# Loading rows and states one block at a time in a hybrid decoder layer

### What is the reference?

```python
def mixer_block(xn, ...):
    sc_b, sc_c, sc_x, z, xbc, dt_raw, q, gates = jnp.split(xn @ w_in, splits, axis=-1)
    ...
    y_a = (sc_b * conv_u) @ w_sc_out
    ...
    y_ssd, ssm_new = ssd_fn(xs, dt, a, bm, cm, ssm_s0)   # state per sample in, new state out
    ...
    y_b = group_rmsnorm(y_ssd, ssm_norm_w, SSM_GROUPS) @ w_ssm_out
    ...
    merged = g_a * y_a + g_b * y_b + g_c * y_c
    return merged @ w_merge_o, (sc_new, ssm_conv_new, ssm_new)

# in the layer, for the prompt and then for the samples
xp = xp + h
xp = xp + swiglu(rmsnorm(xp, norm_ffn_w[l]), w_ffn_gate[l], w_ffn_up[l], w_ffn_down[l])
y_prompt = rmsnorm(xp, norm_final_w)
```

### What does the change do?

The three loads of residual rows ahead of branch B's blocks are issued one each after blocks 1, 3 and 5; the fourth stays. The two states loaded after block 1 are loaded after blocks 1 and 4; the third stays. The four blocks of next-tile rows, issued at the merge's first step, are issued at feed-forward blocks 1, 4, 7 and 10.

```diff
--- before.py
+++ after.py
@@ -278,7 +278,6 @@
             o += final_norm(t - 1)[7 + (c == 12):8 + (c == 12)]
     o += [("cv", t, 22), ("cv", t, 23)]
     o += [s if s[0] in ("s_z", "s_zs", "s_yn", "s_cv", "s_cs", "s_tok", "s_sv") else (s[0], t) + s[1:] for s in scan_order(t)]
-    o.append(("ldx", t, 0))
     if t == NT - 1:
         o.append(("pout",))
     for blk in range(8):
@@ -287,9 +286,11 @@
             o.append(("s_ob", blk))
         if t == 1 and blk in (2, 5):
             o.append(("s_p", {2: 1, 5: 2}[blk]))
-        if t in (1, 2) and blk == 1:
-            o.append(("s_w", t, 0))
-    o.append(("ldx", t, 1))
+        if t in (1, 2) and blk in (1, 4):
+            o.append(("s_w", t, {1: 0, 4: 2}[blk]))
+        if blk in (1, 3, 5):
+            o.append(("ldx", t, blk // 2))
+    o.append(("ldx", t, 3))
     if t in (1, 2):
         o.append(("s_w", t, 1))
     if t == NT - 1:
@@ -2046,20 +2047,13 @@
                 u = NSB * (step[1] - 1) + step[2]
                 pool.wait_ge(S("s_kv"), u)
                 load_kv(u + 2)
-            elif kind == "s_w" and step[2] == 0:
-                t = step[1]
-                pool.wait_ge(S("pj_mm"), (t + 1) * 16)
-                for i in range(3):
-                    b = 8 * (t - 1) + i
-                    if st_slot(b) < 2:
-                        load_state(b)
             elif kind == "s_w":
-                t = step[1]
-                pool.wait_ge(S("mT"), (t + 1) * 8)
-                for i in range(3):
-                    b = 8 * (t - 1) + i
-                    if st_slot(b) == 2:
-                        load_state(b)
+                t, part = step[1:]
+                if part == 1:
+                    pool.wait_ge(S("mT"), (t + 1) * 8)
+                else:
+                    pool.wait_ge(S("pj_mm"), (t + 1) * 16)
+                load_state(8 * (t - 1) + {0: 0, 2: 1, 1: 2}[part])
             elif kind == "s_t":
                 b = step[1]
                 pool.wait_ge(S("s_st"), b * 4 + 4)
@@ -2157,12 +2151,9 @@
                 sp.wait_ge(S("nxm"), max(NORM_NO[("mix", t, 3)], NORM_NO[("mem", 0, 1)]) + 1)
                 sp.wait_ge(S("BY_mm"), (t + 1) * 32)
                 load_nrm(k)
-            if kind == "mg" and step[2:] == (0, 0):
-                t = step[1]
-                if t + 1 < NT:
-                    sp.wait_ge(S("mT"), (t + 1) * 8)
-                    for j in range(4):
-                        load_xn(t + 1, j)
+            if kind == "fg" and step[1] + 1 < NT and step[2] in (1, 4, 7, 10):
+                sp.wait_ge(S("mT"), (step[1] + 1) * 8)
+                load_xn(step[1] + 1, step[2] // 3)
             elif kind == "fg" and step[2] == 0:
                 next_nrm("ffn", step[1], "nxm", NORM_NO[("sffn", 0, 0) if step[1] == NT - 1 else ("ffn", step[1], 3)] + 1)
             elif kind == "dn" and step[2] == 0 and step[1] + 1 < NT:
@@ -2202,7 +2193,8 @@
                 sp.wait_ge(S("fin"), 4)
                 load(ident1, cst[:, 0, :], "hs_ld")
             elif kind == "ldx":
-                _, t, last = step
+                _, t, j = step
+                last = j == 3
                 if t == 0:
                     sp.wait_ge(S("s_sv"), 80)
                     sp.wait_ge(S("s_dve"), V_DVE["v"])
@@ -2214,8 +2206,7 @@
                     sp.wait_ge(S("fin"), 12)
                     if last:
                         sp.wait_ge(S("s_dve"), V_DVE["mT"])
-                for j in ((3,) if last else (0, 1, 2)):
-                    load_x(t, j)
+                load_x(t, j)
             elif kind == "s_w" and step[2] == 0:
                 t = step[1]
                 sp.wait_ge(S("pj_mm"), (t + 1) * 16)
```

### What did one profiled run look like?

One profiled execution on the slowest core, in us unless ns is written; L12 is line 12 of the kernel. 1 busy time (PEld: TensorE's weight loads), 2 busy tenths in 40 slices (PEclk: granted clock), 3 DMA queues, 4 the chain that ended last, 5 costly groups with the idle time before them and its releaser, 6 DMA issues.

```text
span 2001.8 us, 37874 instructions; the slowest of 8 cores (1961.4 to 2001.8 us)
## 1 busy us (share of the span) xinstructions
PE 1837.9 (92%) x12642; PEld 917.6 (46%) x12642; DVE 977.6 (49%) x2205; ACT 901.5 (45%) x2050; POOL 428.8 (21%) x570
## 2 busy tenths in 40 slices
PE   4989989868889999988999999988999999999998
PEld 2544544333344554434444454434444445554553
DVE  4446786122125687523425488723434468743212
ACT  4446664022326666413517576512435667631211
POOL 0013432000000344202320144302321053310000
PEclk9899999989999999999999999999999999999999
DMA  9697779999997987988985555587985433365653
GB/s 214 118 178 153 138 143 167 196 191 182 184 210 185 228 201 168 215 219 191 263 233 181 147 152 143 148 206 194 240 234 183 159 101 110 106 170 138 159 121 101
DMA packets 63180, 349.03 MB, mean 174 GB/s; under 512 B 7136, under 2 KB 8800, under 8 KB 36864
## 3 DMA queue, kind: packets, MB, share of 16 engines
q0 software_dynamic: 27968, 161.30, 45.4%
q1 hardware_dynamic: 35024, 185.31, 26.9%
HBM read 405.21 MB, written 69.56 MB: 237 GB/s over the span
## 4 chain that ended last, share of the span: by engine, by line
PE 70%; DMA 15%; DVE 5%; issue 5%; ACT 4%; DVEq 0%; POOL 0%; ACTq 0%; SPq 0%; POOLq 0%
PE ps L761 35%; DMA WR<-wpk 9%; PE ps L1066 6%; PE ps L998 5%; PE ps L860 4%; PE ps L1015 3%; DMA wsc<-WR 3%; DMA WR<-wsc 2%; PE ps L840 2%; PE ps L766 2%; PE ps L885 1%; PE ps L887 1%; PE ps L1027 1%; PE ps L938 1%; PE ps L852 1%
## 5 line engine op out<-in xcount | busy, mean ns | idle before, releaser
L761 PE MATMUL ps<-G,WR 128*128 128x512 bf16 (+1 forms) x4160 | 936.2, 375 | 60.8 <-DMA WR<-wpk 49.5
L761 PEld LDWEIGHTS ps<-G,WR 128*128 128x128 bf16 x4160 | 394.9, 99 | 495.4 <-issue 116.5
L1974 POOL DMA_DIRECT2D WR<-wpk x115 | 63.5, 553 | 884.3 <-PE ps L766 253.5
L1559 DVE SCALAR_TENSOR_TENSOR sA<-sA,ps 128x512 f32<-128x512 f32 x96 | 65.9, 686 | 242.7 <-PE ps L1015 151.3
L1553 DVE TENSOR_TENSOR HB<-sA,ps 128x512 bf16<-128x512 f32 x88 | 60.3, 687 | 238.0 <-PE ps L761 168.8
L1351 ACT ACTIVATE Ltt<-ps,nbi 128x128 bf16<-128x128 f32 x512 | 146.5, 375 | 53.3 <-PE ps L887 52.7
L1066 PE MATMUL ps<-WR,HB 128*128 128x512 bf16 x704 | 157.4, 384 | 6.6 <-DMA WR<-wpk 6.6
L1460 ACT ACTIVATE sA<-ps 128x512 f32<-128x512 f32 x88 | 52.3, 597 | 174.6 <-PE ps L761 174.5
L998 PE MATMUL ps<-G,WR 128*128 128x512 bf16 x512 | 120.9, 379 | 5.1 <-DVE G L1797 4.6
L860 PE MATMUL ps<-WR,G 128*128 128x512 bf16 x512 | 120.3, 383 | 5.3 <-DVE HB L1559 3.2
L1015 PE MATMUL ps<-YN,WR 128*128 128x512 bf16 x512 | 117.9, 384 | 0.0
(11 more groups left out here) (264 smaller groups left out, 2729.8 us busy)
## 6 DMA issues: line engine op xcount, KB each, us to landing
WR<-wpk POOLq DMA_DIRECT2D x73, 1024.0 KB, 11.7
WR<-wsc SPq DMA_DIRECT2D x71, 1024.0 KB, 6.3
wsc<-WR SPq DMA_DIRECT2D x27, 1024.0 KB, 11.5
WR<-wpk POOLq DMA_DIRECT2D x32, 768.0 KB, 10.1
WR<-wsc SPq DMA_DIRECT2D x32, 768.0 KB, 4.8
G<-st_ssmT POOLq DMA_DIRECT2D x12, 1024.0 KB, 13.0
sssmT<-G POOLq DMA_DIRECT2D x12, 1024.0 KB, 9.0
wsc<-WR SPq DMA_DIRECT2D x12, 768.0 KB, 8.1
```

The lines of the kernel that those rows point to most:

```text
L761: ins = pe.eng.matmul(bank[:, t0:t0 + cn], w3[:, k, c0:c0 + 128], G1[:, k, t0:t0 + cn], start=k == 0, stop=k == 7)
L1559: return dve.eng.scalar_tensor_tensor(out=out, in0=in0, scalar=scalar, in1=in1, op0=op0, op1=op1)
L1974: eng.dma_start(out=WR[i % NSLOT][:, 0:n], in_=src).then_inc(loaded(i)[0], 16)
```

### How long did it take before?

| what | value |
| --- | --- |
| time, median of 3 runs | 1990.96 us (1987.65 to 1994.3) |
| the profiled execution | 2003.37 us, span 2001.8 us on core 0 |
| spans of the 8 cores | 1961.4 to 2001.8 us |
| busy: TensorE, VectorE, ScalarE, GpSimd | 92%, 49%, 45%, 21% |
| TensorE waiting for weight slabs, tile 0, 344 to 585 us | 27.0 + 10.0 + 6.6 us |
| the same, tile 1, 845 to 945 us | 8.9 + 3.5 + 0.5 + 0.5 us |
| the same, tile 2, 1315 to 1415 us | 10.4 + 1.1 + 0.5 + 0.3 us |
| the same, tile 3, 1780 to 1862 us | 0.7 us |

### Faster or slower?

The changed kernel is slower: 2003.22 us, median of 22 runs (1993.89 to 2197.06), against 1993.48 us for the kernel before in the same runs (22, from 1984.94).

The account below looks back on a forecast made before the run. TensorE, busy 92% of the span, bounds the kernel. Of 28 us of slab waits and slow matmuls in tiles 1 and 2, 16 come off and 3 of new waits go on: 13 us less, 1978 us, range 1964 to 1992.

Parts of the forecast that it names:

- the gaps at the end of tile 1's merge: Tile 1, branch B and merge: slab waits of 3.47, 5.43 and 2.42 us plus slow matmuls, about 14 us.
- where 16 were put: Tiles 1 and 2, branch B and merge: 16 us taken off 28 us of slab waits and slow matmuls.
- the 2 MB would fit into the feed-forward of tiles 1 and 2: Feed-forward: next-tile rows need 9 us of transfers against some 9.6 us of spare share, so they fit, but tightly.
- 3 us of new waits: Allowance of 3 us for new waits, set against the 16 us taken off in tiles 1 and 2.
- The share of 0.89: Tile 1's feed-forward: transfer engines busy 0.89 of the time, TensorE 85.77 of 87 us, waiting for almost nothing.
- the merge was the crowded place: End of tile 1's merge: the slab ending the 5.43 us gap shared transfer engines with a state and 2 MB of rows.
- tile 0 could be counted at nothing: Tile 0: short of transfers throughout, 0.93 in its feed-forward, so no gain or loss was counted there.
- splitting residual rows and states would help branch B: Branch B: splitting the pair of 1 MB states ahead of a slab eases the 3.47 us gap, part of which only moves.
- The way to slower that was named: Full feed-forward, tiles 1 and 2: each of four pieces delays a slab 2.3 us, 18 us against 5 gained, 2004 us.

### Why was the prediction wrong?

The forecast was 13 us less, by giving back gaps in tiles 1 and 2; the kernel got some 9 us slower.

The main cause of the loss is the move of the next tile's rows, 2 MB a tile, out of the merge into the feed-forward. With only that move taken back, and the residual rows and states left spread, the slowest core ended at 1988.1 us where the changed kernel's ended at 1996.2 and the one of the kernel before at 1987.5, on one chip: 8.1 (5.2 to 10.9) of the 8.7 us. 4.7 us (2.0 to 7.3) of them are tile 0's and 3.4 (0.4 to 6.2) those of tiles 1 and 2. Stage times below are means of the eight cores from profiles; those of the kernel before are some us long in sum, as its two profiled executions ended at 1984.4 and 1978.3 us in the mean and its runs, averaged over each set, at 1971.0 to 1976.2.

- **That the gaps at the end of tile 1's merge would close: right.** On the slowest cores the waits of 5.43 and 2.42 us for feed-forward slabs went, and the matmuls behind them took 1.91 us instead of 3.24. In the mean of the cores, the start of the feed-forward, up to its first matmul of full width, went from 41.9 to 30.8 us in tiles 1 and 2 together, and branch B ahead of it from 94.5 to 90.8: 14.8 us at most, where 16 were put. Most of it is the work of the residual rows and states: with the rows left at the merge the start was at 34.9 us already.
- **That the 2 MB would fit into the feed-forward of tiles 1 and 2, "9 us of transfers against some 9.6 us of spare share", for 3 us of new waits: this step failed.** The share of 0.89 was an average over 87 us: on the core that it was read from, the transfer engines were busy 0.18 of the first 10.8 us and 0.99 of the other 76.2, the part in which the rows are loaded. From the first full-width matmul on, the two feed-forwards went from 152.1 to 159.6 us when the rows were moved in these two tiles alone, with the residual rows and states spread in both: 7.5 us, and 8.6 in the changed kernel (160.8). On core 7 of the changed kernel it shows as 7.3 us of new waits for slabs behind 945 us in tile 1, and matmuls at 4.97 us instead of 3.63 after the longest: the gap was handed on by some 30 to 70 us.
- **That the merge was the crowded place: this reading of the rows failed.** It was crowded by the rows alone. With them gone the transfer engines were idle 22 to 32% of the time from 893 to 925 us, because two of three slab buffers hold the merge's own slabs until its end and no other load can be issued. The burst had been filling a hole. It did delay the feed-forward's first slabs, by 4.1 us in the two tiles together; the change gave these back, left the hole empty and asked the full stage for the same bytes, for 7.5 us.
- **That tile 0 could be counted at nothing because it was short of transfers throughout: this step failed, and was the dearest.** The transfer engines were busy 0.94 to 0.98 of the time there from branch B to the end of the feed-forward, and 0.71 in the merge once the rows had left it. The merge did not get shorter for it (23.4 us before, 23.2 after), and the feed-forward went from 94.9 to 99.2 us; with the rows back at the merge in tile 0 alone it was 93.6 us. Its waits for slabs went from 10.5 to 14.2 us by that move.
- **That splitting residual rows and states would help branch B: right in the mean, worth nothing in the time.** Alone, with the next tile's rows left at the merge, it took 3.6 us off the mean of the eight cores (1976.2 to 1972.6), and branch B of tiles 1 and 2 went from 94.5 to 90.3 us together; branch B of tile 0, where nothing was put, took some 1.8 us more (56.3 against 54.5 over the profiles with and without the split). But the slowest core went from 1987.5 to 1988.1: the two cores of a neighbouring pair drew apart, from 12 to 21 us, and the time is that of the slowest. Of the 8.7 us that the whole change cost on that chip, 5.0 are in the mean (1976.2 to 1981.2) and 3.7 in the distance of the slowest core from it. The prediction summed one core and left this out.

The way to slower that was named, pieces that delay slabs in the full feed-forward, is the one that came, with 7.5 us in tiles 1 and 2 (3.4 net of the gap that it closed) where 18 were put, and with 4.7 us in tile 0, where it was not looked for.

Why do the rows spread in tiles 1 and 2 alone, with the residual rows and states in bursts, cost nothing (ratio 0.9992, 0.9972 to 1.0013), and 3.4 us once those are spread? Both remove the same waits, so that the second to come brings little but its cost. The start of the two feed-forwards took 41.9 us before, 34.9 with the residual rows and states spread, 30.8 with the rows alone spread, and 30.8 with both; the rest took 152 us wherever the rows were at the merge, and 159.6 with the rows spread in these two tiles, alone as with both.

What stays open: why the cores of a pair draw apart when the loads are spread.

### What carries over to other kernels?

Before a burst of loads is spread, look at what the queues would hold in its place: a stage of full transfers can be full because of the burst itself, and where no buffer is free for anything else the burst may be in a better place than any other. Where a kernel is short of transfers, count bytes and idle transfer time over the whole stretch, not waits in one stage, and look where in a stage its idle transfer time lies before it is given away, as a share is an average: a wait removed is gained only if the stage that takes the bytes has time to spare at the grain in which its loads come. And where the time is that of the slowest core, a better mean is no gain until the spread between cores is known to stay.

### What did the runs show of the hardware?

In the changed kernel neighbouring cores trade time. In the kernel before, the spans of a neighbouring pair (0 and 1, 2 and 3, 4 and 5, 6 and 7) are unrelated over its runs: correlation 0.0 in 27, 25 and 13 runs on the three chips of the experiments, mean distance 12 us. In the changed kernel the correlation is -0.69, -0.74 and -0.83 over 14, 7 and 8 runs, and the mean distance 21 to 23 us, while cores of different pairs stay unrelated (0.0): what one of a pair gains the other mostly loses. With only the residual rows and states spread it is already -0.70 and -0.74, 20 to 21 us apart; with only the next tile's rows spread, in all tiles or in tiles 1 and 2, it is -0.41 and -0.61, 17 us apart. The spans of the changed kernel's profiled run show it:

```profile
core 0: 1992.5 us, clock 0.978
core 1: 1965.9 us, clock 0.986
core 2: 1969.7 us, clock 0.982
core 3: 1996.2 us, clock 0.979
core 4: 1972.2 us, clock 0.982
core 5: 1993.3 us, clock 0.979
core 6: 1978.2 us, clock 0.981
core 7: 1999.1 us, clock 0.982
```

In each pair one core is 21 to 27 us behind, now the even one, now the odd. Much of that is time spent waiting for slabs from the f32 weights: the gate and feed-forward matmuls of the cores behind waited 43.6, 50.7, 45.4 and 50.6 us for these over the whole run, those of the cores ahead 27.9, 28.0, 30.0 and 30.6; in the profile of the kernel before no pair was more than 7.2 us apart in that. The Trainium skill, HBM Reference, Specifications (TRN2), says that the two cores of a memory domain share its bandwidth. The sign of the correlation agrees with a shared supply; no run here shows that it is the memory and not another thing that a pair has in common.
